# Cached keys loaded as runs of 32 numbers with blocks exchanged, and turned by VectorE in blocks of 32 by 32 instead of by TensorE

## The chip, the cores and the metric

One core of one Trainium2 chip runs the whole program. The metric is the device time of one execution in microseconds (us). Engines: PE (TensorE; PEld is its weight load), DVE (VectorE), ACT (ScalarE), POOL (GpSimd), SP (SyncE, which here only issues DMAs).

## What is computed

One step of a streaming encoder layer: a projection of all tokens by `w_in`, a gated short convolution, differential attention, a merge with sigmoid gates, a layer norm, and a mixture of 32 experts. There are 16 meta tokens, 512 new tokens of one prompt stream and 8 running streams ("sample") of 16 new tokens each. Each running stream attends, for each of 8 heads, to 272 cached keys and values (16 meta rows and 256 frames) and to its own new ones. What matters here is:

```
k_all = concat([cache_k (8 streams, 272, 8 heads, 2 x 64), new k])     # per head 128 numbers a key: [k1 | k2]
v_all = concat([cache_v, new v])
s = einsum('bqhmd,bkhmd->bhmqk', q, k_all) * 64 ** -0.5                # contracts over the 64 numbers
p = softmax(masked s);  a = p[:, :, 0] - lam * p[:, :, 1]
o = einsum('bhqk,bkhd->bqhd', a, v_all)                                # contracts over the keys
```

The product for `s` contracts over the 128 numbers of a key, so TensorE needs the cached keys with those numbers on the partitions. In memory each key of a head is a run of 128 float32 numbers (512 bytes), and runs of the same head are 4096 bytes apart.

## The kernel before

All of the change lies in `project_and_attend` (from L105). Its work is a sequence of bodies `body(i)`, one for each turn i = 0 to 8 (`turns`, L185): turns 0 and 1 are written out, turns 2 to 7 are one hardware loop (so addresses come out of registers), and turn 8 is written out. Turn i projects head i (if i < 8) and attends for head i - 1 (if i > 0). The projection of a head has eight units in the order h, cg, bg, gc, ga, k, v, q (L59); unit u multiplies a 1024 x 128 slice of `w_in` with all tokens. float32 accuracy comes from three products of high and low parts, so a unit is 2 halves x 8 slices x 3 = 48 matmuls (L345 to L352) of about 320 columns.

**The weights' path.** SP loads slice u of the weights into `w_raw[:, u % 2]` (L253, 512 KB), after the low part of unit u - 2 has been split off (`split_lo`, L251). ACT casts it to `w_hi` (L552), DVE subtracts for `w_lo` (L786), and PE starts unit u when `split_lo` has counted it (L331). Each engine follows its own written order: ACT and DVE do `split(i, u + 1)` at the head of step u, then evict unit u and do the attention's work of that step.

**The cached keys.** In step u = 6 of SP's body, after the load of unit 6's weights, three DMAs load the keys of head i into `k_cache` (L265, L266: for all 8 streams 128 keys on the partitions, twice 512 KB, and 64 KB with the last 16 of each) and three more load the values into `v_cache`. In turns 1 to 7 both wait for the sample's value product (L263, `O_ROWS`). The load of unit 7's weights stands in SP's queue behind these six. In the next turn, between the matmuls of unit 0, PE turns the 17 tiles of 128 x 128 in five groups (`turn_cache`, L388 to L396, placed by `CACHE_AT`, L327), alternately into the PSUM banks `bank_t` and `bank_o`; ACT copies groups 0, 2 and 4 (L618) and DVE groups 1 and 3 (L872) into `kcT`. After unit 0 comes `sample_scores` (L398: 20 matmuls that read `kcT` and `q_maps`). Turn 8 has no units; there the five groups come one after another ahead of `sample_scores`, with copies by DVE (L867) and ACT (L613). There ACT then casts unit 0 of the branch product's weights (L552), copies rows (L677) and splits `yc` into parts (L691), for which the branch product waits (L374).

At the end of a turn DVE lays out the queries (`lay_out_q`, L974, L980). `bank_t` and `bank_o` are handed over by counts (`fill_t`, `fill_o`, L178 to L183).

Of the kernel before, what the change touches and what calls it, by code (L numbers as in the profile page):

```python
# [32 lines left out]
P = 128  # L33
# [7 lines left out]
TB = TOK // P  # L41
# [63 lines left out]
def project_and_attend(nc, d, keep):  # L105

    with ExitStack() as ctx:
# [53 lines left out]
                 "turned", "turned_hi", "turned_lo", "meta_turned", "meta_hi", "meta_lo", "state_turned", "hist_done", "split_hi", "split_lo", "half_done", "hist_ready",  # L161
                 "k_cache_in", "v_cache_in", "t_full", "t_free", "o_full", "o_free", "r_full", "r_free",
                 "max_ready0", "max_ready1", "exp_done0", "exp_done1", "scores0", "scores1", "mix_ready",
# [13 lines left out]

        fill_t = lambda i, n: 10 * i - 8 + n  # L178
        fill_o = lambda i, n: 7 * i - 7 + n
        rows_t = lambda i, n: n if isinstance(i, int) and i == 0 else fill_t(i, T_ROWS + n)  # L180
        fill_s = lambda i, n: 5 * (i - 1) + n
        T_SAMPLE, T_PROMPT, T_ROWS = 3, 4, 8
        O_TURN, O_ROWS, O_SAMPLE, O_PROMPT, O_NORM = 2, 3, 4, 5, 6  # L183

# [28 lines left out]
        def sync(sp):  # L213
# [28 lines left out]
            def body(i, units, attend):  # L242
                if not units:
                    for m in range(KT):
                        load_branch(0, m, m % 2)
                    return
                for u, name in enumerate(UNITS):
                    n = NU * i + u
                    src = w_view[:, :, bass.ds(sp.snap(i * P + COL[name]) if not isinstance(i, int) else i * P + COL[name], P)]

                    wait(sp, s["split_lo"], n - 1)  # L251
                    if attend or u > 0:
                        sp.dma_start(w_raw[:, u % 2], src).then_inc(w_in_sem[u % 2], 16)  # L253
                    if u == 6:
                        for name, buf, done in (("cache_k", k_cache, "k_cache_in"), ("cache_v", v_cache, "v_cache_in")):
                            srcs = [d[name][0, :, P * t:P * (t + 1), bass.ds(sp.snap(i + 0) if not isinstance(i, int) else i, 1), :]
                                    .rearrange("s p h d -> p s (h d)") for t in range(OWN)]
                            srcs.append(d[name][0, :, OWN * P:CACHED, bass.ds(sp.snap(i + 0) if not isinstance(i, int) else i, 1), :])

                            if isinstance(i, int) and i == 0:  # L260
                                sp.wait_ge(s["turned"], TB)
                            else:
                                sp.wait_ge(s["o_full"], fill_o(i, O_ROWS) + 1)  # L263
                            for t in range(OWN):
                                sp.dma_start(buf[:, t:OWN * STREAMS:OWN, :], srcs[t]).then_inc(s[done], 16)  # L265
                            sp.dma_start(buf[:, 16, :], srcs[OWN]).then_inc(s[done], 16)  # L266

# [18 lines left out]
        def tensor(pe):  # L286
# [39 lines left out]

            CACHE_AT = {(0, 2): 0, (0, 5): 1, (1, 1): 2, (1, 4): 3, (1, 6): 4}  # L327

            def unit(i, u, attend):
                n = NU * i + u  # L330
                pe.wait_ge(s["split_lo"], n + 1)  # L331
                first = u == 0 and not attend
                if u == 0 and attend:
                    pe.wait_ge(s["k_cache_in"], 48 * i)
                for half in range(2):

                    wait(pe, evicted[half], n)
                    cols = columns(u, half)
                    out = bank_u[half][:, 0:cols.stop - cols.start]
                    if first:  # L340
                        pe.wait_ge(s["meta_lo"], 1)
                        pe.wait_ge(s["turned_lo"], (3, TB)[half])
                        if half == 1:
                            pe.wait_ge(s["hist_done"], 1)
                    for k in range(KT):  # L345
                        if first and half == 0 and k == 2:
                            turn_tile(4)
                        pe.matmul(out, w_hi[:, u % 2, k, :], x_hi[:, k, cols], start=(k == 0), stop=False)  # L348
                        pe.matmul(out, w_hi[:, u % 2, k, :], x_lo[:, k, cols], start=False, stop=False)  # L349
                        last = pe.matmul(out, w_lo[:, u % 2, k, :], x_hi[:, k, cols], start=False, stop=(k == KT - 1))  # L350
                        if k == KT - 1:
                            last.then_inc(s["half_done"], 1)  # L352
                        if u == 0 and attend and (half, k) in CACHE_AT:
                            turn_cache(i, CACHE_AT[half, k])

# [31 lines left out]

            def turn_cache(i, f):  # L388
                if f % 2 == 0:
                    bank, full, free, n = bank_t, "t_full", "t_free", fill_t(i, f // 2)  # L390
                else:
                    bank, full, free, n = bank_o, "o_full", "o_free", fill_o(i, f // 2) + 1
                pe.wait_ge(s[free], n)
                for k in range(4 * f, min(4 * f + 4, 17)):
                    last = pe.transpose(bank[:, P * (k % 4):P * (k % 4) + P], k_cache[:, k, :], ident)
                last.then_inc(s[full], 1)  # L396

            def sample_scores(i):  # L398

                pe.wait_ge(s["q_maps_ready"], i)  # L400
                pe.wait_ge(s["t_free"], fill_t(i, 3))
                pe.wait_ge(s["o_free"], fill_o(i, 2) + 1)

# [100 lines left out]
            def body(i, units, attend):  # L504
                if not units:
                    turn_last()
                for u in range(NU):
# [4 lines left out]
                    if attend:  # L512
                        if u == 0:
                            if not units:
                                pe.wait_ge(s["k_cache_in"], 48 * i)
                                for f in range(5):
                                    turn_cache(i, f)
                            sample_scores(i)
                            if not units:

                                pe.wait_ge(s["rows_copied"], 1)
                                branch_product(0, 0, 0)
# [22 lines left out]
        def scalar(act):  # L545
# [64 lines left out]

            def take_cache_last(i, f):
                act.wait_ge(s["o_full"], fill_o(i, f // 2) + 1)
                act.copy(kcT[:, 4 * P * f:4 * P * (f + 1)], bank_o[:]).then_inc(s["o_free"], 1)  # L613

            def take_cache(i, f):
                act.wait_ge(s["t_full"], fill_t(i, f // 2) + 1)
                w = P * min(4, 17 - 4 * f)
                act.copy(kcT[:, 4 * P * f:4 * P * f + w], bank_t[:, 0:w]).then_inc(s["t_free"], 1)  # L618

            def take_probT(i):  # L620
# [81 lines left out]
            def body(i, units, attend):  # L702
                for u in range(NU):
                    if not units and u == 0:
                        take_cache_last(i, 1)
                    if u + 1 < NU:
# [3 lines left out]
                    if units and UNITS[u] not in ("cg", "bg"):  # L710
                        for half in range(2):
                            if attend and u == 0:
                                for f in ((0,), (2, 4))[half]:
                                    take_cache(i, f)
                            evict_half(i, u, half)
# [7 lines left out]
                    if attend:  # L723
                        if u == 0:
                            if not units:
                                take_cache_last(i, 3)
                                store_last()
# [54 lines left out]
        def vector(v):  # L782
# [79 lines left out]

            def take_cache_last(i):
                for f in range(0, 5, 2):
                    v.wait_ge(s["t_full"], fill_t(i, f // 2) + 1)
                    w = P * min(4, 17 - 4 * f)
                    v.tensor_copy(kcT[:, 4 * P * f:4 * P * f + w], bank_t[:, 0:w]).then_inc(s["t_free"], 1)  # L867

            def take_cache(i):
                for f in (1, 3):  # L870
                    v.wait_ge(s["o_full"], fill_o(i, f // 2) + 1)
                    v.tensor_copy(kcT[:, 4 * P * f:4 * P * (f + 1)], bank_o[:]).then_inc(s["o_free"], 1)  # L872

# [109 lines left out]
            def body(i, units, attend):  # L983
                for u in range(NU):
                    if not units and u == 0:
                        take_cache_last(i)
                    if u + 1 < NU:
# [15 lines left out]
                    if attend:  # L1003
                        if u == 0:
                            if units:
                                take_cache(i)
                            else:
                                split_conv()
# [17 lines left out]
                    if attend and u == 5 and not (isinstance(i, int) and i == 1):  # L1026
                        norm(i - 1)
                if units:
                    lay_out_q(i)

# [978 lines left out]
```

## Time and profile before

| | us |
|---|---|
| Three runs | 1172.89, 1175.37, 1176.09 (median 1175.37) |
| The profiled execution, its own time | 1173.94 |
| Its span, first to last instruction | 1172.1 |
| PE busy in the span | 1148.9 (98%) |
| Granted TensorE clock, mean | 0.999 |

The projection and attention stage fills about the first 725 us, turn 0 to 7 about 75 us each from the second on; routing, experts and the combination follow. A busy PE is not PE at its peak, since matmuls overlap: in the rows a matmul of 320 columns is shown with some 0.31 us, while one starts every 0.15 us. Times in a timeline count from the start of the span. SP's own rows show how long each DMA instruction held SP's queue, not how long the transfer took.

### The profile page before, as it was taken

Reading aid. Unit: us, or ns where it says so; the run is one execution under the profiler, and the core shown is the slowest. Engines: PE = TensorE matmul, PEld = TensorE weight load, DVE = VectorE, ACT = ScalarE, POOL = GpSimd, SP = SyncE. Lnnn points to the kernel's source line nnn. Section 1 sums busy time; section 2 is a strip of 40 time slices with the busy share of each in tenths; the row PEclk is TensorE's granted clock in tenths of the full one; section 3 lists DMA queues with packets and bytes.
Section 4 is the critical chain, followed back from the end, with each engine's and each line's share of the span. In section 5 each row is a group of like instructions: output and inputs, shape, how many; then the busy total and the mean of one; then the engine's idle time right before and its main releaser. Section 6 shows DMA issues by size and latency. Waiting matters only on the chain.

```text
span 1172.1 us, 20109 instructions
## 1 busy us (share of the span) xinstructions
PE 1148.9 (98%) x7145; PEld 1019.0 (87%) x7145; DVE 738.1 (63%) x1353; ACT 596.9 (51%) x1007; POOL 88.2 (8%) x91
## 2 busy tenths in 40 slices
PE   9999999999999999999999999999999999999996
PEld 8999999999999998999989999887888888878862
DVE  3326345365463653645555765667899999899945
ACT  3233343434434334343456743303788888888952
POOL 0000000000000000000000000011222222222113
PEclk9999999999999999999999999999999999999999
DMA  6623425315252152431623345823799999999926
GB/s 204 171 78 100 119 67 153 95 48 159 77 151 77 54 152 77 128 107 47 176 79 89 88 117 161 287 90 130 284 359 356 354 362 369 382 367 377 369 73 256
DMA packets 178484, 210.64 MB, mean 180 GB/s; under 512 B 14054, under 2 KB 141543, under 8 KB 178428
## 3 DMA queue, kind: packets, MB, share of 16 engines
q1 hardware_dynamic: 155440, 188.07, 48.4%
q10 hardware_dynamic: 13644, 10.77, 2.9%
q0 software_dynamic: 9344, 11.03, 2.7%
q8 instruction: 37, 0.61, 0.2%
q14 instruction: 19, 0.16, 0.0%
HBM read 200.19 MB, written 32.71 MB: 199 GB/s over the span
## 4 chain that ended last, share of the span: by engine, by line
PE 81%; DMA 6%; DVE 5%; ACT 3%; issue 2%; DVEq 1%; SPq 0%; ACTq 0%; POOLq 0%
PE bank_u L348 13%; PE bank_u L349 13%; PE bank_u L350 13%; DMA first_up<-in_w_gate_up 5%; PE banks L1578 3%; PE banks L1576 3%; PE banks L1577 3%; PE bank_u L364 3%; PE bank_u L365 3%; PE bank_u L366 3%; PE bank_s L452 2%; DVE w_lo_space L1712 2%; PE banks L1566 2%; PE banks L1601 2%; PE banks L1600 2%
## 5 line engine op out<-in xcount | busy, mean ns | idle before, releaser
L348 PE MATMUL bank_u<-x_hi,w_hi 128*128 128x320 f32 (+2 forms) x1024 | 326.0, 318 | 0.4 <-DVE x_lo L791 0.4
L349 PE MATMUL bank_u<-x_lo,w_hi 128*128 128x320 f32 (+2 forms) x1024 | 318.3, 311 | 0.0
L350 PE MATMUL bank_u<-x_hi,w_lo 128*128 128x320 f32 (+2 forms) x1024 | 317.1, 310 | 0.0
L348 PEld LDWEIGHTS bank_u<-x_hi,w_hi 128*128 128x128 f32 x1024 | 192.5, 188 | 8.5 <-issue 7.0
L349 PEld LDWEIGHTS bank_u<-x_lo,w_hi 128*128 128x128 f32 x1024 | 192.9, 188 | 0.0
L350 PEld LDWEIGHTS bank_u<-x_hi,w_lo 128*128 128x128 f32 x1024 | 192.8, 188 | 0.0
L786 DVE TENSOR_TENSOR w_lo<-w_raw,w_hi 128x1024 fp32r<-128x1024 f32 x80 | 97.8, 1222 | 114.5 <-ACT w_hi L552 113.8
L552 ACT CAST w_hi<-w_raw 128x1024 fp32r<-128x1024 f32 x80 | 83.5, 1043 | 41.9 <-issue 28.4
L1576 PE MATMUL banks<-w_hi_space,xT_hi 128*128 128x512 f32 x256 | 102.5, 400 | 0.0
L1578 PE MATMUL banks<-w_hi_space,xT_lo 128*128 128x512 f32 x256 | 99.9, 390 | 0.0
L1577 PE MATMUL banks<-w_lo_space,xT_hi 128*128 128x512 f32 x256 | 99.8, 390 | 0.0
L631 ACT ACTIVATE prob<-bank_s,neg_max 128x512 f32<-128x512 f32 (+4 forms) x80 | 45.6, 571 | 88.0 <-DVE neg_max L887 88.0
L1712 DVE TENSOR_TENSOR w_lo_space<-second_up,w_hi_space 128x1024 fp32r<-128x1024 f32 x64 | 75.5, 1221 | 7.5 <-ACT w_hi_space L1652 7.2
L1712 DVE TENSOR_TENSOR w_lo_space<-first_up,w_hi_space 128x1024 fp32r<-128x1024 f32 x61 | 72.0, 1221 | 7.5 <-ACT w_hi_space L1652 7.4
L1652 ACT CAST w_hi_space<-second_up 128x1024 fp32r<-128x1024 f32 x64 | 64.1, 1050 | 13.4 <-DMA second_up<-in_w_gate_up 11.0
L1297 POOL TENSOR_SCALAR of_block<-const_sb,picks,choice_id 128x32 f32<-128x32 f32 x16 | 7.6, 490 | 789.2 <-DVE picks L1370 789.2
L1652 ACT CAST w_hi_space<-first_up 128x1024 fp32r<-128x1024 f32 x60 | 60.1, 1052 | 12.3 <-DMA first_up<-in_w_gate_up 11.0
L1578 PEld LDWEIGHTS banks<-w_hi_space,xT_lo 128*128 128x128 f32 x256 | 48.1, 188 | 10.3
L1577 PEld LDWEIGHTS banks<-w_lo_space,xT_hi 128*128 128x128 f32 x256 | 48.2, 188 | 9.1
L1576 PEld LDWEIGHTS banks<-w_hi_space,xT_hi 128*128 128x128 f32 x256 | 48.1, 188 | 9.0
L1539 POOL DMA_INDIRECT y_choice<-y_rows,choice x32 | 32.7, 1021 | 228.2 <-ACT y_rows L1670 220.6
L1601 PE MATMUL banks<-w_hi_space,aT_lo 128*128 128x512 f32 x124 | 48.5, 391 | 0.0
(310 smaller groups left out, 2183.3 us busy)
## 6 DMA issues: line engine op xcount, KB each, us to landing
w_raw<-in_w_in SPq DMA_DIRECT2D x64, 512.0 KB, 4.1
first_up<-in_w_gate_up SPq DMA_DIRECT2D x16, 2048.0 KB, 12.4
second_up<-in_w_gate_up SPq DMA_DIRECT2D x16, 2048.0 KB, 12.4
first_down<-in_w_down SPq DMA_DIRECT2D x16, 1024.0 KB, 11.8
second_down<-in_w_down SPq DMA_DIRECT2D x16, 1024.0 KB, 11.5
k_cache<-in_cache_k SPq DMA_DIRECT2D x16, 512.0 KB
v_cache<-in_cache_v SPq DMA_DIRECT2D x16, 512.0 KB
w_raw<-in_w_branch SPq DMA_DIRECT2D x16, 512.0 KB, 4.4
```

The source lines that it names most:

```text
L348: pe.matmul(out, w_hi[:, u % 2, k, :], x_hi[:, k, cols], start=(k == 0), stop=False)
L349: pe.matmul(out, w_hi[:, u % 2, k, :], x_lo[:, k, cols], start=False, stop=False)
L350: last = pe.matmul(out, w_lo[:, u % 2, k, :], x_hi[:, k, cols], start=False, stop=(k == KT - 1))
L552: act.copy(w_hi[:, u % 2], w_raw[:, u % 2]).then_inc(s["split_hi"], 1)
L631: act.activation(prob[:, m, 0:w], bank_s[m][:, 0:w], ACT.Exp, bias=neg_max[:, m:m + 1], scale=SCALE, accum_out=row_sum[:, m:m + 1]).then_i ...
L786: v.tensor_tensor(w_lo[:, u % 2], w_raw[:, u % 2], w_hi[:, u % 2].bitcast(F32), ALU.subtract).then_inc(s["split_lo"], 1)
L1576: pe.matmul(bank_g[par][:], xT_hi[:, par, k, :], up_hi[:, k, :], start=(k == 0), stop=False)
L1577: pe.matmul(bank_g[par][:], xT_hi[:, par, k, :], up_lo[:, k, :], start=False, stop=False)
L1578: last = pe.matmul(bank_g[par][:], xT_lo[:, par, k, :], up_hi[:, k, :], start=False, stop=(k == KT - 1))
L1601: last = pe.matmul(out[:, cols], lo[:, k, :], down_hi[:, par, k, cols], start=False, stop=(k == 1))
L1652: act.copy(up_hi[:, 2 * x:2 * x + 2, :], up_raw[par][:, 2 * x:2 * x + 2, :]).then_inc(up_hi_done, 1)
L1712: v.tensor_tensor(up_lo[:, s, :], up_raw[par][:, s, :], up_hi[:, s, :].bitcast(F32), ALU.subtract).then_inc(up_lo_done, 1)
```

## The change

The keys are loaded in 40 DMAs a head instead of 3. For each of four groups g of 32 partitions there are 8 DMAs (one a stream) of 32 rows x 8 runs and 2 DMAs of 16 rows x 4 runs; each run is 32 numbers (128 bytes). Partition 32 g + r then holds, for each block of 32 keys, the numbers 32 g to 32 g + 31 of key r. One DVE instruction turns each 32 x 32 block of the whole `k_cache` (128 x 2176) into `kcT`, which gives the same `kcT` as before. It stands at the end of the turn that loads the keys (turn i for head i), ahead of `lay_out_q`. The semaphore `kc_turned` counts it: PE's `sample_scores` waits for it, and so does SP before it loads the next head's keys. The values' load is unchanged, but its wait now stands behind the keys' DMAs. PE's transposes of the cache and the copies out of PSUM by ACT and DVE are gone; the counts of `bank_t` and `bank_o` follow.

```diff
-        fill_t = lambda i, n: 10 * i - 8 + n
-        fill_o = lambda i, n: 7 * i - 7 + n
+        fill_t = lambda i, n: 7 * i - 5 + n
+        fill_o = lambda i, n: 5 * i - 5 + n
...
-                        for name, buf, done in (("cache_k", k_cache, "k_cache_in"), ("cache_v", v_cache, "v_cache_in")):
-                            srcs = [d[name][0, :, P * t:P * (t + 1), bass.ds(sp.snap(i + 0) if not isinstance(i, int) else i, 1), :]
-                                    .rearrange("s p h d -> p s (h d)") for t in range(OWN)]
-                            srcs.append(d[name][0, :, OWN * P:CACHED, bass.ds(sp.snap(i + 0) if not isinstance(i, int) else i, 1), :])
-
-                            if isinstance(i, int) and i == 0:
-                                sp.wait_ge(s["turned"], TB)
-                            else:
-                                sp.wait_ge(s["o_full"], fill_o(i, O_ROWS) + 1)
-                            for t in range(OWN):
-                                sp.dma_start(buf[:, t:OWN * STREAMS:OWN, :], srcs[t]).then_inc(s[done], 16)
-                            sp.dma_start(buf[:, 16, :], srcs[OWN]).then_inc(s[done], 16)
+                        head = bass.ds(sp.snap(i + 0) if not isinstance(i, int) else i, 1)
+                        keys_in, values_in = d["cache_k"][0, :, :, head, :], d["cache_v"][0, :, :, head, :]
+
+                        if isinstance(i, int) and i == 0:
+                            sp.wait_ge(s["turned"], TB)
+                        else:
+                            sp.wait_ge(s["kc_turned"], i)
+                        for g in range(4):
+                            rows, part = slice(32 * g, 32 * (g + 1)), keys_in[:, :, :, 32 * g:32 * (g + 1)]
+                            for x in range(STREAMS):
+                                sp.dma_start(k_cache[rows, OWN * x:OWN * (x + 1), :].rearrange("r t (a c) -> r (t a) c", c=32),
+                                             part[x, 0:OWN * P].rearrange("(a r) h c -> r a (h c)", r=32)).then_inc(s["k_cache_in"], 16)
+                            for x in range(2):
+                                sp.dma_start(k_cache[32 * g + 16 * x:32 * g + 16 * (x + 1), 16, :].rearrange("r (a c) -> r a c", c=32),
+                                             part[x:STREAMS:2, OWN * P:CACHED].rearrange("a r h c -> r a (h c)")).then_inc(s["k_cache_in"], 16)
+
+                        if not (isinstance(i, int) and i == 0):
+                            sp.wait_ge(s["o_full"], fill_o(i, O_ROWS) + 1)
+                        for t in range(OWN):
+                            sp.dma_start(v_cache[:, t:OWN * STREAMS:OWN, :],
+                                         values_in[:, P * t:P * (t + 1)].rearrange("s p h d -> p s (h d)")).then_inc(s["v_cache_in"], 16)
+                        sp.dma_start(v_cache[:, 16, :], values_in[:, OWN * P:CACHED]).then_inc(s["v_cache_in"], 16)
...
             def unit(i, u, attend):
-                if u == 0 and attend:
-                    pe.wait_ge(s["k_cache_in"], 48 * i)
-                        if u == 0 and attend and (half, k) in CACHE_AT:
-                            turn_cache(i, CACHE_AT[half, k])
...
             def sample_scores(i):
                 pe.wait_ge(s["q_maps_ready"], i)
-                pe.wait_ge(s["t_free"], fill_t(i, 3))
-                pe.wait_ge(s["o_free"], fill_o(i, 2) + 1)
+                pe.wait_ge(s["kc_turned"], i)
...
-            def take_cache(i):
-                for f in (1, 3):
-                    v.wait_ge(s["o_full"], fill_o(i, f // 2) + 1)
-                    v.tensor_copy(kcT[:, 4 * P * f:4 * P * (f + 1)], bank_o[:]).then_inc(s["o_free"], 1)
+            def turn_cache(i):
+
+                v.wait_ge(s["k_cache_in"], 640 * (i + 1))
+                v.transpose(kcT[:], k_cache[:].rearrange("p t d -> p (t d)")).then_inc(s["kc_turned"], 1)
...
                 if units:
+                    turn_cache(i)
                     lay_out_q(i)
```

PE's `turn_cache`, ACT's `take_cache` and `take_cache_last` and DVE's `take_cache_last` go with their calls.

## Rows read from the trace of the kernel before

**Rows 1.** The page, busy time by engine:
```profile
PE 1148.9 (98%) x7145; PEld 1019.0 (87%) x7145; DVE 738.1 (63%) x1353; ACT 596.9 (51%) x1007; POOL 88.2 (8%) x91
```
**Rows 2.** Groups of instructions of PE, 60 to 620 us, shapes kept apart:
```profile
L395 PE MATMUL bank_t<-const_sb,k_cache 128*128 128x128 f32 x72 | 12.2, 278 | 2.2 <-ACT v_rows L651 1.9 <-DVE kcT L867 0.3
...
L395 PE MATMUL bank_o<-const_sb,k_cache 128*128 128x128 f32 x64 | 9.6, 273 | 0.4 <-ACT kcT L613 0.4
```
**Rows 3.** Timeline of PE's weight loads (start, duration, instruction) at a unit's ends:
```profile
66.06 0.19 PEld L348 LDWEIGHTS bank_u<-x_hi,w_hi 128*128 128x128 f32 x1
...
375.66 0.19 PEld L348 LDWEIGHTS bank_u<-x_hi,w_hi 128*128 128x128 f32 x1
...
385.28 0.16 PEld L407 LDWEIGHTS bank_s<-kcT,q_maps 128*32 128x32 f32 x8 [0.25 <-issue]
...
442.45 0.19 PEld L348 LDWEIGHTS bank_u<-x_hi,w_hi 128*128 128x128 f32 x1
...
449.46 0.34 PEld L492 LDWEIGHTS bank_s<-square,ones 128*128 128x128 f32 x2
```
**Rows 4.** The copies out of PSUM in turn 8, from the tile kcT:
```profile
L613 ACT COPY kcT<-bank_o x2: 582/584/585, 606.1 to 607.6; 128x512 f32<-128x512 f32 x2
```
**Rows 5.** Timeline of SP's queue, turn 5 (x2: two instructions, merged):
```profile
412.16 0.37 SPq L253 DMA_DIRECT2D w_raw<-in_w_in  x1
412.71 1.89 SPq L265 DMA_DIRECT2D k_cache<-in_cache_k  x2
...
416.26 3.02 SPq L265 DMA_DIRECT2D v_cache<-in_cache_v  x2
...
422.25 0.38 SPq L253 DMA_DIRECT2D w_raw<-in_w_in  x1
```
**Rows 6.** Landing of a weight slice: page, median of all; trace, that of 422.25:
```profile
w_raw<-in_w_in SPq DMA_DIRECT2D x64, 512.0 KB, 4.1
...
DMA to landing us min/median/max: 4.7/4.7/4.7
```
**Rows 7.** Timeline of two DMAs behind each other, in the loop (SP, then ACT):
```profile
337.13 0.44 SPq L265 DMA_DIRECT2D k_cache<-in_cache_k  x1
337.76 0.44 SPq L265 DMA_DIRECT2D k_cache<-in_cache_k  x1
...
444.24 0.34 ACTq L659 DMA_DIRECT2D out_new_k_prompt<-k_rows  x1
444.73 0.39 ACTq L660 DMA_DIRECT2D out_new_k_prompt<-k_rows  x1
```
**Rows 8.** Timeline of SP's queue where code is written out (turns 0 and 1, later):
```profile
40.00 0.58 SPq L265 DMA_DIRECT2D k_cache<-in_cache_k  x1
40.62 0.68 SPq L265 DMA_DIRECT2D k_cache<-in_cache_k  x1
...
725.71 0.90 SPq L272 DMA_DIRECT2D w_out_raw<-in_w_out  x2
```
**Rows 9.** DMA view of 738 to 739 us (the router's weights, rows of 128 and 16 bytes):
```profile
DMA packets 1254, 0.12 MB, mean 121 GB/s; under 512 B 1248, under 2 KB 1248, under 8 KB 1254
...
q1 hardware_dynamic: 1254, 0.12, 98.8%
```
**Rows 10.** The page, ACT's cast; timeline of DVE at a turn's end:
```profile
L552 ACT CAST w_hi<-w_raw 128x1024 fp32r<-128x1024 f32 x80 | 83.5, 1043 | 41.9 <-issue 28.4
...
433.82 4.15 DVE L936 RECIPROCAL root<-root 128x640 f32<-128x640 f32 x1
...
446.99 1.23 DVE L786 TENSOR_TENSOR w_lo<-w_raw,w_hi 128x1024 fp32r<-128x1024 f32 x1 [6.82 <-ACT w_hi L552]
...
456.38 1.23 DVE L786 TENSOR_TENSOR w_lo<-w_raw,w_hi 128x1024 fp32r<-128x1024 f32 x1 [5.59 <-ACT w_hi L552]
```
**Rows 11.** Windows at the end: length, busy PE, PEld, DVE, ACT, POOL (count), clock, DMA, GB/s:
```profile
1165.00:1166.00 1.00, 0.44 (x2) 0.00 (x0) 0.52 (x1) 0.00 (x0) 1.00 (x1) 1.00 0.10 37
...
1170.00:1171.00 1.00, 0.00 (x0) 0.00 (x0) 0.00 (x0) 0.00 (x0) 0.00 (x0) 0.69 1.02 379
```

More of the change, by code:

```diff
@@ L161, in project_and_attend @@
                  "turned", "turned_hi", "turned_lo", "meta_turned", "meta_hi", "meta_lo", "state_turned", "hist_done", "split_hi", "split_lo", "half_done", "hist_ready",
-                 "k_cache_in", "v_cache_in", "t_full", "t_free", "o_full", "o_free", "r_full", "r_free",
+                 "k_cache_in", "v_cache_in", "kc_turned", "t_full", "t_free", "o_full", "o_free", "r_full", "r_free",
                  "max_ready0", "max_ready1", "exp_done0", "exp_done1", "scores0", "scores1", "mix_ready",
@@ L174, in project_and_attend @@
         exp_done = [s["exp_done0"], s["exp_done1"]]
-        fill_t = lambda i, n: 10 * i - 8 + n
-        fill_o = lambda i, n: 7 * i - 7 + n
+        fill_t = lambda i, n: 7 * i - 5 + n
+        fill_o = lambda i, n: 5 * i - 5 + n
         rows_t = lambda i, n: n if isinstance(i, int) and i == 0 else fill_t(i, T_ROWS + n)
         fill_s = lambda i, n: 5 * (i - 1) + n
-        T_SAMPLE, T_PROMPT, T_ROWS = 3, 4, 8
-        O_TURN, O_ROWS, O_SAMPLE, O_PROMPT, O_NORM = 2, 3, 4, 5, 6
+        T_SAMPLE, T_PROMPT, T_ROWS = 0, 1, 5
+        O_TURN, O_ROWS, O_SAMPLE, O_PROMPT, O_NORM = 0, 1, 2, 3, 4
         def turns(eng, body, second_branch):
@@ L325, in tensor @@
             warm(2)
-            CACHE_AT = {(0, 2): 0, (0, 5): 1, (1, 1): 2, (1, 4): 3, (1, 6): 4}
             def unit(i, u, attend):
@@ L386, in branch_product @@
                             between()
[L388 to L396, printed above, removed]
             def sample_scores(i):
                 pe.wait_ge(s["q_maps_ready"], i)
-                pe.wait_ge(s["t_free"], fill_t(i, 3))
-                pe.wait_ge(s["o_free"], fill_o(i, 2) + 1)
+                pe.wait_ge(s["kc_turned"], i)
                 for g in range(2):
@@ L513, in body @@
                         if u == 0:
[L514 to L517, printed above, removed]
                             sample_scores(i)
@@ L609, in store_gate @@
                               gate[:, int(name == "ga"), :]).then_inc(gate_stored[name == "ga"], 16)
[L611 to L618, printed above, removed]
             def take_probT(i):
@@ L703, in body @@
                 for u in range(NU):
-                    if not units and u == 0:
-                        take_cache_last(i, 1)
                     if u + 1 < NU:
@@ L711, in body @@
                         for half in range(2):
-                            if attend and u == 0:
-                                for f in ((0,), (2, 4))[half]:
-                                    take_cache(i, f)
                             evict_half(i, u, half)
@@ L725, in body @@
                             if not units:
-                                take_cache_last(i, 3)
                                 store_last()
@@ L861, in evict_bg @@
                                     bank_u[half][:, 0:w], conv[:, w * half:w * (half + 1)], ALU.mult).then_inc(evicted[half], 1)
[L863 to L867, printed above, removed]
-            def take_cache(i):
-                for f in (1, 3):
-                    v.wait_ge(s["o_full"], fill_o(i, f // 2) + 1)
-                    v.tensor_copy(kcT[:, 4 * P * f:4 * P * (f + 1)], bank_o[:]).then_inc(s["o_free"], 1)
+            def turn_cache(i):
+                v.wait_ge(s["k_cache_in"], 640 * (i + 1))
+                v.transpose(kcT[:], k_cache[:].rearrange("p t d -> p (t d)")).then_inc(s["kc_turned"], 1)
             def maximum(i, n, w):
@@ L984, in body @@
                 for u in range(NU):
-                    if not units and u == 0:
-                        take_cache_last(i)
                     if u + 1 < NU:
@@ L1004, in body @@
                         if u == 0:
-                            if units:
-                                take_cache(i)
-                            else:
+                            if not units:
                                 split_conv()
```

## The prediction, made before the changed kernel ran

> **What bounds the kernel now.** I read the page's busy times first: PE is busy for 1148.9 of 1172.1 us [rows 1], so work taken off PE counts nearly in full, and so does every microsecond that PE is made to wait. Next, the groups of PE: turning the cache is 136 matmuls, eight times 17, with 2.2 + 0.4 us of waiting ahead of them [rows 2]. Last, SP's queue, because the change puts 37 more instructions a head into it, ahead of a load that PE needs: there the reader is to see how long one DMA instruction holds the queue, and how late unit 7's weights already come [rows 5]. A measurement of this kernel can tell about 0.3% (3.5 us) from no change.
>
> **What is removed from PE.** Unit 0 of turn 5 runs from 375.66 to 385.28, 9.62 us; unit 7, the same 48 matmuls with nothing between, from 442.45 to 449.46, 7.01 us [rows 3]. The difference is 2.6 us, of which 0.25 us stands ahead of sample_scores and may stay: I take 2.4 us for each of turns 1 to 7, 16.8 us. In turn 8 the five groups stand alone, but the branch product behind them waits for ACT's splits of yc; ACT's chain loses only its two copies of 0.58 us, so I take 1.1 us there [rows 4]. **Gain: 17.9 us.** The copies that ACT and DVE lose in the other turns lie beside PE's work, and are worth nothing.
>
> **What is added to DVE.** No row shows a block transpose. By the number of columns it lies between the subtraction's 1.23 us for 1024, which makes 2.6 us for 2176, and the reciprocal's 4.15 us for 640, which makes 14.1 us [rows 10]. I take 2.6, since it too only moves each number once. DVE is free from 448.22 to 456.38 but for 0.5 us of queries, and PE needs the queries and kcT only after the next unit 0, at 451.24 + 7.0 = 458.3: up to some 9.5 us cost nothing, 14.1 us cost 4.5 us in each of seven turns. The transpose's wait for the keys holds up the queries behind it, with the same slack.
>
> **What is added to SP's queue.** The 3 key loads become 40, behind them the 3 value loads, then unit 7's weights. The wait for kc_turned is for the turn before and is long met, so the first still starts at 412.71. Let c be the spacing of two key loads and p the time of one 512-byte packet on one of 16 engines. A weight slice is 64 packets an engine, keys or values 136. A slice lands 4.1 us after its issue in the median; the one issued at 422.25 lands at 426.95, 14.8 us after the issue at 412.16, with 64 + 136 + 136 + 64 = 400 packets between [rows 5, 6]. So f + 64 p = 4.1 and f + 400 p = 14.8: p = 32 ns, f = 2.1 us. In the new order the values are issued at 412.71 + 40 c, and unit 7's slice, 200 packets later, lands 8.4 us after that. Cast and subtraction add 1.04 + 1.23 and some 0.1 us [rows 10]: 2.4 us. PE wants to start unit 7 at 442.45 [rows 3]. **PE waits 40 c - 18.9 us**, nothing for c under 0.47.
>
> c in the loop: one key load has the shape of the w_raw load (contiguous in a partition, three dimensions at the source), which held SP for 0.37 us [rows 5]; the time from the end of one cache load to the start of the next, when both took 0.44 us, was 0.19 us [rows 7]. That gives 0.57, which I take. Ends: 0.48, the spacing of ACT's two stores in the same loop (0.49), and 0.63, that of SP's own cache loads [rows 7]. Written out, in turns 0 and 1, ends are 0.45 (two loads in 0.90 us) and 0.62 (40.00 to 40.62); I take 0.50, near the first since those loads too are contiguous in a partition [rows 8]. The instruction counts here, not the bytes.
>
> Wait of PE: turns 2 to 7, 6 x (22.8 - 18.9) = 23.4 us. Turn 0 has no attention, so its keys start at 40.00 and unit 7 wants to start at 66.06 [rows 3, 8]: 40.00 + 20 + 8.4 + 2.4 - 66.06 = 4.7 us. Turn 1 lies as the loop does: 20 - 18.9 = 1.1 us. **Loss: 29.2 us.** Nothing gives it back, since PE is the bound in the units around. Unit 8's slice is issued right behind unit 7's and was due a unit later: no further wait. Less work lies in unit 0, but SP's start of the keys moves along with the units, so the distances stand.
>
> **The packets.** 8704 packets of 128 bytes replace 2176. In the row of small packets 16 engines at 98.8% took 1254 in 1 us, 12.6 ns each [rows 9]; 544 an engine make 6.9 us, well inside the 22.8 us of issuing, so they cost nothing. The Trainium skill (DMA: Bandwidth & Descriptors, Issuing engines are not separate DMA queues) says that the time a sequencer takes to initiate a DMA is usually small relative to the DMA itself. By that rule the keys would take 6.9 us, unit 7's weights would come in time and the sum would be the gain alone, 1157.5 us on the median. The trace speaks against it here: 0.37 to 0.44 us for an instruction whose 256 packets need 0.2 us.
>
> **Sum.** -17.9 + 29.2 = +11.3 us on the profiled execution's own 1173.9 (span 1172.1 and 1.8 around it). The median shown is 1175.4, 1.4 us higher; on it the forecast is 1186.7, say 1187.
>
> **The rivals.**
> 1. *Slower, by the late weights (the forecast): 1187, chance 0.50.* For it: the fixed time of each SP instruction in every row.
> 2. *Faster: the issue is quick enough, chance 0.26.* The mechanism is the same place with c under its turning point: 6 x (40 c - 18.9) + 5.8 = 17.9 gives c = 0.523 (turning point, written-out turns as above). For it: ACT's spacing of 0.49, and 32 rows instead of 128 might take SP less. Against it: SP's own gap of 0.19. With 0.48 in the loop and 0.45 written out, the waits are 6 x 0.3 + 2.7 = 4.5 us, and the time is 1175.4 - 13.4 = 1162.
> 3. *About the same, chance 0.07*: c between 0.51 and 0.54, 1172 to 1179.
> 4. *The small packets bind, chance 0.06.* They must take over 0.57 / 16 = 36 ns each. At 50 ns the keys take 27.2 us instead of 22.8 (20 in turns 0 and 1), and the waits grow by 6 x 4.4 + 2 x 7.2 = 41 us: 1228. Against it: 12.6 ns, though for a source that lies together, where the keys are 4096 bytes apart. The Trainium skill (DMA: Bandwidth & Descriptors, Specifications) puts the least size for full rate at 512 bytes and names a read-modify-write below it; the 12.6 ns of the trace don't show one.
> 5. *The clock falls in the waits, chance 0.06.* After PE's last work at 1165.44 the granted clock held full speed (2.4 GHz) until the window 1170 to 1171, whose 0.69 puts the fall to 1.2 GHz at 1170.4, after 4.9 us without work [rows 11]. Waits of 3.9 us stay below that; those of 6.3 us at c = 0.63 would not, and if half of unit 7 then ran at half speed it would cost 3.5 us in each of six turns, 21 us: 1187 + 21 = 1208. The Trainium skill (TensorE: Matmul & The Clock Gate, Why this matters for your kernels) warns of idle gaps between bursts of matmuls for that reason; the trace agrees that idleness does it.
> 6. *DVE binds, chance 0.05*: at 14.1 us a transpose, 7 x 4.5 = 31.5 us more, 1218.
>
> That the change doesn't do what it says I can exclude for PE (the transposes and their evictions go from the code); for SP it is rival 2.
>
> **The numbers.** Low end: rival 2 at 1162, and a little under, 1160. High end: c = 0.63 and 0.62 give 6 x 6.3 + 9.5 + 5.9 = 53.2 us of waiting, +35.3: 1211. Beyond lie rivals 4 and 6 and a part of 5. Slower: 0.50 + 0.06 + 0.06 + 0.05 = 0.67; same 0.07; faster 0.26. As cases of both signs hold much of the chance: the forecast's own range is 1179 to 1205.
>
> **What would show it.** SP's timeline: 40 rows a head, 0.57 us apart, values issued 22.8 us after the first key. Unit 7's slice is issued some 24 us behind the first key load instead of 9.5. The waits of PE: a new wait of PE or PEld at L348 for DVE's w_lo, some 3.9 us, eight times, and ACT's cast waiting for the DMA into w_raw. Unit 0 takes 7.0 us and has no L395. DVE shows eight transposes of 2.6 us. If the rows of SP are 0.50 apart or less, the prediction's sign is wrong; if PE waits elsewhere than at unit 7, its mechanism is.

## The result, and the profile after

| | before | after |
|---|---|---|
| Median, us | 1173.96 (20 runs, 1171.94 to 1178.51) | 1177.74 (20 runs, 1174.12 to 1180.02) |
| Ratio to before, 95% interval | | 1.0027 [1.0018, 1.0035] |
| Profiled execution: own time, span | 1173.94, 1172.1 | 1174.39, 1172.6 |
| Granted TensorE clock, mean | 0.999 | 0.994 |

By the ratio the kernel became slower by 3.2 us, with an interval of 2.1 to 4.1 (the two medians are 3.8 apart): the direction of the forecast, at about a third of its size (11.3 us), below its own range of 1179 to 1205, and at the edge of the 3.5 us that I had called distinguishable. The profiled execution of after is one of its quickest; to have one fixed place, I compare below the moment when SP issues the first load of `w_out_raw`, behind the attention stage and the first branch product: 725.71 before [rows 8], 729.23 after, 3.5 us later. The spans of the two profiled executions differ by only 0.5 us, so 3.0 us of it came back later in that execution; the medians show no such return.

The page of after, busy time by engine, then three groups of its fifth part (busy, mean ns, then idle time ahead and what ended it):

```profile
PE 1137.1 (97%) x7009; PEld 1008.7 (86%) x7009; DVE 747.2 (64%) x1344; ACT 585.1 (50%) x984; POOL 88.1 (8%) x91
...
PE 56%; SPq 13%; DMA 12%; DVE 7%; issue 6%; ACT 3%; DVEq 1%; ACTq 0%; POOLq 0%
...
L354 PE MATMUL bank_u<-x_hi,w_hi 128*128 128x320 f32 (+2 forms) x1024 | 323.9, 316 | 14.9 <-DVE w_lo L760 14.6
...
L541 ACT CAST w_hi<-w_raw 128x1024 fp32r<-128x1024 f32 x80 | 83.5, 1044 | 115.2 <-DMA w_raw<-in_w_in 69.6
```

PE has 136 instructions fewer and 11.8 us less work than in [rows 1], and yet the span didn't shrink. The chain that ended last says why: SP's queue has 13% of it. ACT's cast now waits 69.6 us for the DMA into `w_raw`, where [rows 10] had mostly "issue" ahead of it. PE's first matmul of a unit waits for `w_lo`. The list of what PE's weight loads wait for gives that wait as a total (us, times, longest), and a timeline shows its place in turns 0 and 4:

```profile
PEld bank_u L354 <- DVE w_lo L760: 16.8, 8, 5.4
```
```profile
71.60 0.29 PEld L354 LDWEIGHTS bank_u<-x_hi,w_hi 128*128 128x128 f32 x1 [5.44 <-DVE w_lo L760]
...
372.10 0.19 PEld L354 LDWEIGHTS bank_u<-x_hi,w_hi 128*128 128x128 f32 x1 [1.40 <-DVE w_lo L760]
```

There are eight such waits, each at unit 7: 5.44, 2.19, 2.17, 1.32, 1.40, 1.47, 1.31 and 1.50 us in turns 0 to 7. SP's queue in turn 4, ahead of the wait at 372.10 (start, time held, instructions merged):

```profile
340.42 0.37 SPq L253 DMA_DIRECT2D w_raw<-in_w_in  x1
340.89 4.13 SPq L265 DMA_DIRECT2D k_cache<-in_cache_k  x8
345.20 0.82 SPq L268 DMA_DIRECT2D k_cache<-in_cache_k  x2
...
356.44 3.81 SPq L265 DMA_DIRECT2D k_cache<-in_cache_k  x8
360.44 0.82 SPq L268 DMA_DIRECT2D k_cache<-in_cache_k  x2
361.44 1.02 SPq L274 DMA_DIRECT2D v_cache<-in_cache_v  x2
362.55 0.84 SPq L276 DMA_DIRECT2D v_cache<-in_cache_v  x1
363.65 1.92 SPq L253 DMA_DIRECT2D w_raw<-in_w_in  x2
```

The 40 key loads take from 340.89 to 361.44, 20.55 us, so **one takes 0.514 us** with its gap. By itself each holds the queue for 0.317 us, as the groups of the tile `k_cache` say (min/median/max in ns, first and last start), with the transpose below them:

```profile
L265 SPq DMA_DIRECT2D k_cache<-in_cache_k x256: 316/317/2086, 40.1 to 583.8; - x128
...
L268 SPq DMA_DIRECT2D k_cache<-in_cache_k x64: 312/317/1162, 44.2 to 584.8; - x64
...
L840 DVE STREAM_TRANSPOSE kcT<-k_cache x8: 2437/2437/2439, 75.5 to 601.2; 128x2176 f32<-128x2176 f32 x8
```

The maxima, 2086 and 1162 ns, are single loads that were held longer. Turns 0, 1 and 2 each had such loads: their 40 loads took 21.0, 21.8 and 21.5 us. In turns 1 and 2 the wait was 2.2 us instead of the 1.3 to 1.5 of the later turns.

The last thing to see is the clock. Windows of after, turn 0 at unit 7, then turn 8 ahead of the branch product (length, busy PE, PEld, DVE, ACT, POOL, granted clock, DMA share, GB/s):

```profile
66.00:68.00 2.00, 0.44 (x5) 0.16 (x2) 0.00 (x0) 0.00 (x0) 0.00 (x0) 1.00 1.19 269
68.00:70.00 2.00, 0.00 (x0) 0.00 (x0) 0.00 (x0) 0.76 (x1) 0.00 (x0) 0.62 1.21 291
70.00:72.00 2.00, 0.40 (x1) 0.40 (x2) 1.23 (x1) 1.72 (x6) 0.00 (x0) 0.50 0.13 30
72.00:74.00 2.00, 2.00 (x9) 2.00 (x9) 0.00 (x0) 0.73 (x1) 0.00 (x0) 0.50 0.28 67
74.00:76.00 2.00, 2.00 (x11) 2.00 (x10) 1.65 (x2) 0.32 (x1) 0.00 (x0) 0.67 1.11 333
...
608.00:612.00 4.00, 0.41 (x4) 0.21 (x2) 1.96 (x2) 3.39 (x6) 0.00 (x0) 0.90 0.37 97
612.00:613.00 1.00, 0.76 (x3) 0.79 (x4) 1.00 (x3) 1.00 (x2) 0.00 (x0) 0.50 0.12 21
613.00:618.00 5.00, 5.00 (x21) 5.00 (x20) 4.93 (x8) 4.95 (x8) 0.00 (x0) 0.50 0.01 3
618.00:620.00 2.00, 2.00 (x15) 2.00 (x15) 1.69 (x5) 1.80 (x4) 0.00 (x0) 0.99 0.00 0
```
```profile
612.21 0.28 PEld L368 LDWEIGHTS bank_u<-x_hi,w_hi 128*128 128x128 f32 x1 [4.00 <-issue]
```

Twice the clock fell to 1.2 GHz (0.50) while PE stood still, and the work behind it ran at half speed: from 71.6 to about 75.3 in turn 0 and from 612.2 to about 618 in turn 8. The second place is new: with the transposes gone, PE reaches the branch product earlier than ACT's splits of `yc` and stands idle for 4.00 us in one piece. Before, the clock in 610 to 616 was 1.00. From the start of the first group of the branch product to that of the second it is 10.21 us after (612.21 to 622.42) and 8.27 us before (610.67 to 618.94): the fall costs 1.9 us there.

Unit 0 of turn 5 after, without the transposes (its first weight load, and the first of `sample_scores` behind it):

```profile
380.89 0.19 PEld L354 LDWEIGHTS bank_u<-x_hi,w_hi 128*128 128x128 f32 x1
...
388.18 0.16 PEld L400 LDWEIGHTS bank_s<-kcT,q_maps 128*32 128x32 f32 x8 [0.20 <-issue]
```

That is 7.29 us for 9.62 before [rows 3], so 2.33 less; turns 2 to 7 all give these two times, and turn 1 gives 7.29 for 9.14, 1.85 less.

**The books, up to the branch stage.** Waits 16.8; falls of the clock 1.7 in turn 0 (some 3.7 us of work at half speed; e2 below has the same stretch without the fall) and 1.9 in turn 8; gain 6 x 2.33 + 1.85 = 15.8 in turns 1 to 7 and 0.9 in turn 8. That is +3.7 us, and the mark moved by 3.5.

### The profile page after: what moved, and what is told of

Same layout as the page of the kernel before. It is cut to its first block, busy times and chain, and to the rows that moved or that the text cites. A ratio compares the mean times of both kernels' runs of the same rounds, so it can differ in the third digit from the quotient of the medians.

```text
span 1172.6 us, 20484 instructions
## 1 busy us (share of the span) xinstructions
PE 1137.1 (97%) x7009; PEld 1008.7 (86%) x7009; DVE 747.2 (64%) x1344; ACT 585.1 (50%) x984; POOL 88.1 (8%) x91
## 4 chain that ended last, share of the span: by engine, by line
PE 56%; SPq 13%; DMA 12%; DVE 7%; issue 6%; ACT 3%; DVEq 1%; ACTq 0%; POOLq 0%
SPq L265 9%; PE bank_u L354 7%; DMA first_up<-in_w_gate_up 7%; PE bank_u L355 6%; PE bank_u L356 6%; DMA w_raw<-in_w_in 4%; PE bank_u L368 3%; PE bank_u L370 3%; PE bank_u L369 3%; PE banks L1543 3%; PE banks L1542 3%; PE banks L1541 3%; SPq L268 2%; DVE w_lo_space L1677 2%; DVE w_lo L760 2%
## 5 line engine op out<-in xcount | busy, mean ns | idle before, releaser
L354 PEld LDWEIGHTS bank_u<-x_hi,w_hi 128*128 128x128 f32 x1024 | 193.0, 189 | 25.2 <-DVE w_lo L760 16.8
L541 ACT CAST w_hi<-w_raw 128x1024 fp32r<-128x1024 f32 x80 | 83.5, 1044 | 115.2 <-DMA w_raw<-in_w_in 69.6
```

The costliest lines, as they stand in the source:

```text
L541: act.copy(w_hi[:, u % 2], w_raw[:, u % 2]).then_inc(s["split_hi"], 1)
```

## The experiments

Two theories. **Issue**: what counts is the number and the hold time of the DMA instructions ahead of unit 7's weights in SP's queue; the gain on PE is all there, and waits and clock falls eat it. **Bytes or packets**: the small packets delay the weight slice, so that it would be late wherever the instructions stand. Ratios are to before, run beside them on the same chip; before was 1173.57 us beside e1, e3, e4 and e7, and 1174.66 beside e2, e6, e8 and e9.

| | median us (range, runs) | ratio [95%] | clock |
|---|---|---|---|
| e1, keys from POOL's queue | 1158.29 (1156.77 to 1159.27, 4) | 0.987 [0.9853, 0.9886] | 0.997 |
| e7, half the keys behind unit 7's weights | 1156.77 (1155.49 to 1159.47, 4) | 0.9853 [0.9837, 0.987] | 0.994 |
| e3, 48 instructions, same packets | 1221.62 (1221.05 to 1223.67, 4) | 1.0415 [1.0397, 1.0432] | 0.976 |
| e4, before with 40 key loads | 1243.31 (1241.41 to 1243.84, 4) | 1.0596 [1.0578, 1.0614] | 0.977 |
| e2, throw-away matmuls in turn 0 | 1176.58 (1173.54 to 1178.93, 12) | 1.002 [1.0009, 1.003] | 0.996 |
| e8, the same in turns 0 and 8 | 1175.66 (1173.87 to 1177.5, 11) | 1.001 [1.0001, 1.002] | 0.995 |
| e6, transpose twice | 1177.25 (1175.19 to 1179.97, 11) | 1.002 [1.0008, 1.0032] | 0.993 |
| e9, e7 with matmuls in turn 8 | 1156.49 (1154.93 to 1157.72, 5) | 0.9849 [0.9833, 0.9864] | 0.999 |

**e1: the same 40 loads, issued by POOL**, whose queue has nothing else to do in this stage. SP keeps the values and the weights; the 40 loads inside the loop over q are the same, with `g.dma_start`.

```diff
-                        else:
-                            sp.wait_ge(s["kc_turned"], i)
-                        for g in range(4):
...
+            for i in range(HEADS):
+                keys_in = d["cache_k"][0, :, :, i:i + 1, :]
+                if i == 0:
+                    g.wait_ge(s["turned"], TB)
+                else:
+                    g.wait_ge(s["kc_turned"], i)
+                for q in range(4):
...
```

> The change with its 40 key loads a head issued from POOL's queue instead of SP's; packets, the block transpose and everything else as in the change. Theory 1 (SP's issue time makes unit 7's weights late): SP's queue is free, PE's waits of 16.8 us at unit 7 and the fall of the clock in turn 0 go, and what is left is the gain of 17.7 us: 1174 - 18 = 1156 to 1158. Theory 2 (it is the 69632 small packets, or DVE's transposes, that cost time): they are still there, so the time stays above 1170.

Measured: 1158.29 us, 1.3% below before, and no wait for `w_lo` at unit 7 is left. The packets are the same, so they are not what made the weights late. POOL's queue is held longer by each load than SP's (tile `k_cache`):

```profile
L293 POOL DMA_DIRECT2D k_cache<-in_cache_k x256: 582/582/809, 16.8 to 535.1; - x128
```

No wait of PE shows it. The clock still fell in turn 8, behind the same 4.00 us of idleness.

**e7: all on SP, but only 20 of the 40 ahead of unit 7's weights**; the other 20 stand behind them.

```diff
-                    if u == 6:
+                    if u in (6, 7):
...
-                        for g in range(4):
+                        for g in ((0, 1) if u == 6 else (2, 3)):
```

The wait for `turned` or `kc_turned` and the values' loads stay in u == 6, the values behind groups 0 and 1.

> The change with the key loads of two groups of partitions ahead of unit 7's weights and the values, and those of the other two behind unit 7's weights; all still on SP, the same 40 instructions. Theory 1: unit 7's weights are issued 10 us earlier and no wait of PE is left at L354: 1156 to 1158. Theory 2: the same packets and transposes, so above 1170.

Measured: 1156.77, as expected. Nothing is issued less or elsewhere; only the order differs. SP's queue in turn 4 of e7:

```profile
329.59 4.15 SPq L266 DMA_DIRECT2D k_cache<-in_cache_k  x8
...
338.95 0.82 SPq L269 DMA_DIRECT2D k_cache<-in_cache_k  x2
339.99 1.01 SPq L276 DMA_DIRECT2D v_cache<-in_cache_v  x2
341.22 0.91 SPq L278 DMA_DIRECT2D v_cache<-in_cache_v  x1
342.41 0.83 SPq L253 DMA_DIRECT2D w_raw<-in_w_in  x1
343.43 5.60 SPq L266 DMA_DIRECT2D k_cache<-in_cache_k  x8
```

Its first key load is at 329.59, so unit 7's slice is issued 12.8 us behind it, where after has 22.8 (340.89 to 363.65). None of the waits for `w_lo` is left.

**e3: 8 instructions more, no packet more.** In group 0 each of the 8 large loads is cut into its two tiles.

```diff
                             for x in range(STREAMS):
-                                sp.dma_start(k_cache[rows, OWN * x:OWN * (x + 1), :]...)
+                                for t in range(OWN if g == 0 else 1):
+                                    tiles = slice(OWN * x + t, OWN * x + t + 1) if g == 0 else slice(OWN * x, OWN * (x + 1))
...
+                                    sp.dma_start(k_cache[rows, tiles, :]...)
...
-                v.wait_ge(s["k_cache_in"], 640 * (i + 1))
+                v.wait_ge(s["k_cache_in"], 768 * (i + 1))
```

> The change with 48 key loads a head: the eight of the first group are cut in two halves of 4 runs, same packets, same bytes. Theory 1: 8 x 0.50 us = 4.0 us more wait in each of the eight turns, 32 us; the waits of turns 1 to 7 come to 5.4 to 6.2 us, as long as turn 0's 5.4 us is in the change, where the clock fell, so it falls in most turns and costs some 2 us in each: 1178 + 32 + up to 14 = 1210 to 1224. Theory 2: the same packets, so 1178.

Measured: 1221.62. Waits of PE's weight loads in e3, then windows of the 8 us behind the waits of turns 1 to 3 (columns as above):

```profile
PEld bank_u L357 <- DVE w_lo L763: 47.9, 8, 8.9
```
```profile
154.40:162.40 8.00, 8.00 (x37) 8.00 (x38) 3.58 (x2) 2.52 (x6) 0.00 (x0) 0.64 0.49 138
236.70:244.70 8.00, 8.00 (x38) 8.00 (x39) 3.58 (x2) 2.52 (x6) 0.00 (x0) 0.67 0.51 147
317.50:325.50 8.00, 7.97 (x45) 7.98 (x46) 3.58 (x2) 2.58 (x6) 0.00 (x0) 0.81 0.50 141
```

The waits grew from 16.8 to 47.9 us, 3.9 us a head for 8 instructions: 0.49 us each. That is the price of an instruction, taken alone. The time grew by 43.9 us against after, 12.8 more than the waits did. The clock is the likely rest: in the 8 us behind each of the eight waits of e3 its mean was 0.61 to 0.81, where after has a fall in turns 0 and 8 alone. Waits of 5.2 to 6.5 us in turns 1 to 7 let it fall; if the rest is the clock's alone, that is some 1.8 us a turn (12.8 / 7).

**e4: the kernel before, with its keys in 40 DMAs**, of whole runs of 512 bytes, and its transposes on PE. The count of instructions alone, without small packets and without any gain.

```diff
+                            if name == "cache_k":
...
+                                for x in range(STREAMS):
+                                    for t in range(OWN):
+                                        for r in (slice(0, 64), slice(64, 128)):
+                                            sp.dma_start(buf[r, OWN * x + t, :], keys_in[x, P * t + r.start:P * t + r.stop]...)
+                                for x in range(STREAMS):
+                                    sp.dma_start(buf[META * x:META * (x + 1), 16, :], keys_in[x, OWN * P:CACHED]...)
+                                continue
```

> The kernel before with its keys loaded in 40 DMAs a head instead of 3 (32 of 64 partitions by one run of 512 bytes, 8 of 16 partitions), so PE still turns the cache and no packet is under 512 bytes. Theory 1: the waits of the change appear without the rest of it, 16.8 us at unit 7 and some 2 us by the clock in turn 0: 1174 + 19 = 1193, less if these simpler instructions hold SP for less than 0.50 us each (at 0.45: some 1180). Theory 2: no small packets, so 1174.

Measured: 1243.31, 5.96% above before, far more than expected. The shape of the load was what I had missed. The groups of its tile `k_cache`, then its waits:

```profile
L269 SPq DMA_DIRECT2D k_cache<-in_cache_k x256: 468/469/1775, 39.5 to 644.3; - x128
...
L271 SPq DMA_DIRECT2D k_cache<-in_cache_k x64: 315/316/583, 60.8 to 648.6; - x64
```
```profile
PEld bank_u L357 <- DVE w_lo L795: 53.0, 8, 9.6
```

A load over 64 partitions held SP for 0.468 us; one over 16 partitions for 0.316, nearly as the 0.317 of one over 32. In turn 5 the 40 loads took from 456.76 to 481.89, 25.1 us, and the formula of the forecast gives a wait of 25.1 - 18.9 = 6.2 us; turns 4 to 7 measured 5.93, 5.90, 6.00 and 5.88. So the formula holds to 0.3 us in the other kernel too, once the issue time is right. The waits are 53.0 of the 69.7 us; the clock was 0.65 to 0.82 in the 8 us behind each of the eight, and if it has the other 16.7, a fall costs 2.1 us.

**e2 and e8: keep PE busy in the waits.** Throw-away matmuls ahead of unit 7 of turn 0 (e2), and also ahead of the branch product in turn 8 (e8). `warm(n)` issues n such matmuls into a bank that nobody reads; nothing of the computation changes. The second part of the diff is in e8 alone.

```diff
+                if isinstance(i, int) and i == 0 and u == 7:
+                    warm(20)
                 pe.wait_ge(s["split_lo"], n + 1)
...
+                                pe.wait_ge(s["o_free"], fill_o(i, O_TURN) + 1)
+                                warm(17)
                                 pe.wait_ge(s["rows_copied"], 1)
```

> The change with 20 throw-away matmuls of PE (some 4.3 us of work on a bank that nobody reads) in turn 0, ahead of its wait for unit 7's weights. Theory 1: PE's wait there ends when it did, but the clock no longer falls in it, so the first 3.7 us of unit 7 run at full speed: 2 us faster than the change, 1176, and the granted clock of 60 to 80 us stays at 1.00. Theory 2 (the fall costs nothing, since PE waits again later for other things): 1178.

> The same and 17 throw-away matmuls (3.7 us) in turn 8, between the sample's scores and the branch product, where PE has 4.0 us without work in the change and the clock was at 1.2 GHz from 612 to 618 us. Theory 1: the wait in turn 8 is new because the transposes went from there, and the fall that it brings takes back more than the 0.9 us that their removal gave; without it another 1 to 3 us come back: 1173 to 1175. Theory 2: that part is paced by ACT's and DVE's splits, not by PE, so as e2_warm.

Measured: 1176.58 and 1175.66, so 1.2 and 2.1 us below after. The interval of e2's ratio overlaps that of after (1.0018 to 1.0035), so its median alone shows nothing; e8's only touches it. The clock stood at 1.00 where the matmuls were (in e2 it still fell in turn 8), as a window of e8 in turn 8 shows:

```profile
612.00:616.00 4.00, 3.96 (x31) 3.80 (x30) 3.65 (x6) 4.00 (x8) 0.00 (x0) 1.00 0.10 18
```

The profiled executions show the cost itself. From the start of unit 7 in turn 0 to the beginning of the wait in turn 1 it is 73.8 us in after (71.60 to 145.38) and 72.1 in e2 (71.52 to 143.64), 1.7 less; the first group of the branch product takes 8.27 us in e8 (613.65 to 621.92), as before, and 10.21 in after. Of these 3.6 us the medians gave back 2.1. In e8's profiled execution a new fall stood in turn 2, behind a wait of 3.80 us (windows, same columns):

```profile
220.00:221.00 1.00, 0.00 (x0) 0.00 (x0) 0.45 (x1) 1.00 (x3) 0.00 (x0) 1.00 0.33 76
221.00:222.00 1.00, 0.17 (x1) 0.17 (x2) 0.78 (x1) 1.00 (x3) 0.00 (x0) 0.62 0.00 0
222.00:224.00 2.00, 2.00 (x8) 2.00 (x9) 0.00 (x0) 0.91 (x4) 0.00 (x0) 0.50 0.25 66
```

PE had stopped at 218.0 there (its next weight load is at 221.83). Whether such a fall recurs often enough to make up the rest isn't settled. The length of the gap alone doesn't decide it: in turn 2 of e2 PE waited 3.41 us and the clock stayed at 1.00, and in turn 8 of e6 it fell behind 3.32 us.

**e6: the transpose twice.** A second identical transpose on DVE, at 2.44 us.

> The change with the block transpose done twice, 2.44 us more of DVE at the end of each turn. Theory 1: DVE has that time to spare in every turn, in turn 8 too, where PE stands 4.0 us without work behind the scores: no change, 1178. Theory 2 (the transpose holds up the next weights or the queries): up to 8 x 2.4 = 20 us more, 1198.

Measured: 1177.25, as after. DVE's part is hidden with room for at least 2.4 us more.

**e9: e7 with the matmuls of turn 8.**

> e7_around with 17 throw-away matmuls in turn 8, as in e8_warm_both. Theory 1: no wait at unit 7 and no fall of the clock in turn 8: 1 to 3 us under e7_around's 1156.8, 1154 to 1156. Theory 2: 1157.

Measured: 1156.49, not to be told from e7's 0.9853 by ratio (0.9849 [0.9833, 0.9864]); the clock is 0.999. Its mark (the load of `w_out_raw`) is at 708.40, 17.3 us before that of the kernel before: that is about the gain on PE with neither late weights nor a fall, where the units above add up to 16.7.

## Why the prediction was right or wrong

**What PE loses: right.** Unit 0 became 2.33 us shorter in turns 2 to 7, where I had 2.4, and 1.85 in turn 1. Turn 8 gave 0.9 of the 1.1. The whole, forecast at 17.9, shows as 17.3 at e9's mark.

**DVE: right, though 2.6 was a choice between 2.6 and 14.1 and not a measured price.** 2.44 us, and hidden (e6). Rival 6 is out.

**The packets: right.** From 341 to 361 the queue of SP moved 10022 packets at 44.3% of 16 engines, 14.2 ns each, where I had 12.6; e1 and e7 move the same packets without a late weight. Rival 4 is out. On the rule of the Trainium skill (DMA: Bandwidth & Descriptors, Issuing engines are not separate DMA queues) that initiation is usually small against the DMA, this kernel is the other case: SP took 0.514 us to issue a load whose 256 packets, 16 an engine, are 0.23 us of work at 14.2 ns.

**Late weights at unit 7, of the form 40 c - 18.9: right.** Place, releaser and number of waits are as forecast. With the measured 20.55 us of turn 4 it gives 1.65; measured 1.40. From unit 7's values onward, the slice landed 8.2 us behind the values' issue (8.4 forecast).

**The step that failed is c in the loop: I took 0.57, and it is 0.514.** Its two parts were the hold time of one instruction and the gap behind it. The gap was right (0.19 taken; 0.514 less 0.317 is 0.20, and it is 0.18 in the rows of eight that took 3.81 us), the hold time was not: I took the 0.37 us of the `w_raw` load [rows 5] for the nearest shape, and it is 0.317. e4 shows that it goes with the shape: 0.468 over 64 partitions, 0.317 over 32, 0.316 over 16. By what rule isn't shown: the `w_raw` load over 128 partitions took less than e4's over 64, and loads of 16, 64 and 256 packets all took 0.316 or 0.317. I had noted under rival 2 that 32 rows might take SP less than 128, and then not used it. On 40 instructions 0.056 us is 2.2 us a turn, multiplied by six: the waits of turns 2 to 7 came to 9.2 us for 23.4. The step before it that made this dangerous is the leverage: a result that is the difference of 22.8 and 18.9 moves by 58% when its first term moves by 10%.

**What went the other way.** Turns 0 and 1 waited 5.4 and 2.2 us for 4.7 and 1.1. The written-out spacing of 0.50 was right (eight loads in 3.95 us and a gap of 0.04), but held loads stretched the 40 to 21.0 and 21.8 us. All waits together: 16.8 for 29.2. With these waits and the gain of the forecast the sum would have been -17.9 + 16.8, about -1 us, no change (rival 3, whose c of 0.51 to 0.54 this is). What made it slower is **rival 5, the clock**, which I had let begin only with waits of 6.3 us, since the one fall that the trace of before shows came 4.9 us after PE's last work [rows 11]. In after it came 2.3 us into the wait of turn 0 (idle from 66.2; the 0.62 of 68 to 70 puts it at 68.5) and 3.0 us into that of turn 8 (idle from 608.2; the 0.90 puts it at 611.2). I read the one fall at 4.9 us as a limit, and it is none. I also priced rival 5 at unit 7 alone and did not ask where else PE would now stand idle: in turn 8 I counted 1.1 us as gained, and the idle stretch that this left cost 1.9. The warning in the Trainium skill (TensorE: Matmul & The Clock Gate, Why this matters for your kernels) about idle gaps between bursts holds here for gaps of 4.0 and 5.4 us; behind the gaps of 2.19 us in turn 1 and 1.40 us in turn 4 of after the clock stayed at 1.00.

So the mechanism stood and the size was 8 us too large. That the direction came out right was luck: with its own terms at their measured size the forecast gives about -1 us, and the sign came from the falls of the clock, a term that the sum had at zero. With the gain of e9's mark the terms are 16.8 - 17.3 + 3.6 = +3.1 us, for the measured 3.2. e1 and e7 show that the sign did not belong to the transposition by VectorE but to the place of its loads in SP's queue.

## What to carry to other kernels

Before a few large DMAs become many small ones, count the instructions that the queue then has ahead of the next load that is due, at some 0.5 us each here, and take the hold time from a load of the very same shape, or give the forecast the whole range of those at hand. If that reaches the slack, put part of them behind the due load, or on an idle queue: here that turned +0.3% into -1.5% and -1.3%. Where work is taken off TensorE, look at what it then waits for: a stretch of idleness in one piece can cost the clock as well as the time (some 1.7 and 1.9 us here).

## What the runs showed of the hardware

- A load of keys held SP's queue for 0.317 us over 32 partitions, 0.316 over 16 and 0.468 over 64 (e4), the `w_raw` load over 128 for 0.37; over 32 partitions it held POOL's for 0.582 (e1). In the loop some 0.18 us lay behind each on SP. Single ones were held for 1.2 to 2.1 us, for a reason that the trace does not show.
- The block transpose of 128 x 2176 float32 numbers took DVE 2.437 us, each time.
- The clock fell 2.3, 3.0 and 3.2 us after PE's last work (turns 0 and 8 of after, turn 2 of e8), where it took 4.9 us at the end of before. It fell behind a gap of 3.32 us (e6, turn 8) and not behind one of 3.41 us (e2, turn 2). Why they differ stays open.
- In e7's profiled execution the clock was 0.86, 0.50 and 0.79 in the three windows from 12 to 18 us, with PE busy throughout, where before, after and e9 show 1.00. PE had waited 1.44 us just before; in e2 it had waited 1.46 us at the same place, and the clock stayed at 1.00. The edit does not reach that stretch, and the cause stays open.
